# Hybrid encoder layer on one core: the first eight projection jobs reordered and split in halves, one weight difference moved to GpSimd

## The chip, the cores and the metric

The kernel runs on one core of a Trainium2 chip. The metric is device time in microseconds (us) of that core for one launch. Engines are called PE (matmul), DVE (vector), ACT (scalar), POOL (GpSimd) and SP (the engine that issues nearly all DMAs); each works through its own instructions strictly in the order in which the program lists them, and they meet only through semaphores.

## The reference, cut to what matters

One encoder layer is applied to two groups of 512 tokens of width 1024. After a norm, one matrix `w_in` (1024 x 1792) gives q, k, v, the input `xr` of a recurrence (512 channels) and its gate (512 channels). Attention runs on q, k, v; the recurrence runs over `xr`; both are joined by `w_out`, and 16 experts follow.

```python
h = _rmsnorm(x, norm1_g)
proj = jnp.einsum('bsd,de->bse', h, w_in)
q, k, v, xr, gate = jnp.split(proj, [...], axis=-1)
xc = _centred_dwconv(xr, conv_w, conv_b)
h_lru = (_rglru_direction(xc, ..., False) + _rglru_direction(xc, ..., True))
lru_out = h_lru * jax.nn.gelu(gate, approximate=True)
mixed = jnp.concatenate([attn_out, lru_out], axis=-1)
x = x + jnp.einsum('bse,ed->bsd', mixed, w_out)
return x + _expert_choice_moe(_rmsnorm(x, norm2_g), ...)
```

In `_rglru_direction` two block-diagonal products with sigmoids (`r`, `i`) give `a = exp(log_a)` and `mult * i * xc`, and a scan along the tokens, once in each direction, gives the result.

## The kernel before, in words

Every product is made of three matmuls of fp32r parts: high times high, low times high, high times low (`product`). A high part is an ACT copy (`..._hi`), a low part is a DVE subtraction (`..._lo`).

The tokens come as eight blocks of 128 (`x_nat`, blocks 0 to 3 of the first sequence, 4 to 7 of the second). Each is squared and summed (ACT), scaled (DVE), turned by eight PE transposes into banks 4 to 7, and split into `hT_hi` (ACT) and `hT_lo` (DVE). The 1792 columns of `w_in` come as seven groups of 256 (`GROUPS`): 0 and 1 for `xr`, 2 to 4 for q, k, v, 5 and 6 for the gate. A group is four jobs, so there are 28 (`ORDER`), each of which fills one of banks 0 to 3. In the `xr` and gate groups a job is 128 channels of one sequence: 24 matmuls of 512 columns; jobs 0 and 1 of a group are the first sequence. In the q, k, v groups it is two token blocks: 48 matmuls of 256 columns. Job n waits until job n-4 has been taken out of its bank (`evacuated`).

One list, `steps`, written out by the program, is walked by PE, ACT and DVE alike: each does its share of a step and waits by semaphore for the others'. So the place of a step in the list fixes what stands ahead of it on each of the three engines. For each job n the list holds: the matmuls (`project`), a `scan` if one is due, the copy of job n-1 out of its bank (`empty`), the split of a weight group (`w_hi` on ACT, `w_lo` on DVE) if one is due, and then what `LRU_AT[n]` holds.

`LRU_AT` places the recurrence. It goes over four tiles of 128 channels, `ct` 0 to 3: `conv` (DVE, then the splits `xc_hi`, `xc_lo`, `bd_hi`, `bd_lo`), `gates` for direction 0 and 1 (12 PE matmuls each, then sigmoids `rt` and `ib` on ACT), `decay` (six ACT exponentials and tanh; two DVE products), `scan` (DVE, with ACT roots in it, ending in `lru_out`). Two waits tie tile `ct` to `ct - 1`:

```python
                if ct or d:
                    pe.wait_ge(sigm_done, 4 * ct + 2 * d)     # gates on PE
...
                if ct:
                    act.wait_ge(scan_done, ct)                # ahead of ib on ACT
```

So the gates of direction 1 of a tile wait until `ib` of direction 0 has been made, and that waits until the scan of the tile before has ended. `LRU_AT` also holds the work that prepares q and k for attention (`prepare`: `square`, `sum`, `rstd`, `rotate`, `norm`, `hi`, `lo`), from job 16 on (`PREP_FROM`). `square(b)` on ACT waits for `sum(b-1)` on DVE, since there is one buffer `qk_sq`. The rotations need tables (`cos_sin`, `gains`) that SP loads and POOL multiplies out (`tab`).

After job 27 comes attention: 64 slots, in each of which PE makes one block of scores, DVE a row maximum, ACT an exponential, POOL a scaling (`prob`), and then transposes and products. From slot 34 on ACT and DVE also split the weights `w_out` (`wo_hi`, `wo_lo`, 12 halves, of the first six of its eight row tiles), and ACT and POOL split `lru_out` (`mixL_hi`, `mixL_lo`). Then come the output projection, the routing, and the experts, which take over half of the span.

Of the kernel before, what the change touches and what calls it, by code (L numbers as in the profile page):

```python
# [22 lines left out]
F32 = mybir.dt.float32  # L23
# [15 lines left out]
def layer_program(nc, x0, x1, norm1_g, w_in, q_norm_g, k_norm_g, conv_w, conv_b, lru_w_r, lru_b_r,  # L39
# [80 lines left out]
    x_norm = at("x_norm", SM + 20 * K, [P, 2, D], F32)  # L120
    junk = at("junk", SM + 28 * K, [P, D], F32)
# [91 lines left out]
    xn_ready, xt_done, ht_hi_done, ht_lo_done = sem("xn_ready"), sem("xt_done"), sem("ht_hi_done"), sem("ht_lo_done")  # L213
    wraw_loaded, whi_done, wlo_done = sem("wraw_loaded"), sem("whi_done"), sem("wlo_done")
# [25 lines left out]
    wo_hi_done, wo_lo_done = sem("wo_hi_done"), sem("wo_lo_done")  # L240
# [23 lines left out]
    ORDER = [(g, j) for g in range(3) for j in range(JOBS)]  # L264
# [152 lines left out]
    def _(sp):  # L417
# [15 lines left out]
        for b in range(NB):  # L433
            src = (x0 if b < BPS else x1)[0, (b % BPS) * P:(b % BPS + 1) * P, :]
            sp.dma_start(x_nat[:, b, :], src).then_inc(x_loaded[b], 16)
            if b == 0:
                sp.dma_start(g1b[:, :], norm1_g[0:1, :].to_broadcast([P, D])).then_inc(g1_loaded, 16)
            if b == 1:
                for at_row, rows_in in rows:
                    sp.dma_start(vec_rows[at_row:at_row + rows_in.shape[0], :], rows_in).then_inc(vec_loaded, 16)  # L440
            if b == BPS - 2:
                load_w(0)
# [10 lines left out]
        for g in range(1, NG):  # L453
            sp.wait_ge(wlo_done, g)
# [4 lines left out]
            if g == NG - 2:  # L459
# [76 lines left out]
    def _(pool):  # L536
# [125 lines left out]
    def _(act):  # L662
# [36 lines left out]
        for step in steps:  # L699
            kind, arg = step[0], step[1:]  # L700
            if kind in ("sum_squares", "normalise"):
                b = arg[0] + (kind == "normalise")
                if b < NB:

                    act.wait_ge(x_loaded[b], 16)
                    act.activation(junk[:, :], x_nat[:, b, :], ACT.Square, accum_out=sumsq1[:, b:b + 1]).then_inc(sumsq_ready, 1)
                    act.wait_ge(sumsq_ready, b + 1)
                    act.activation(root1[:, b:b + 1], sumsq1[:, b:b + 1], ACT.Sqrt, scale=1.0 / D, bias=eps).then_inc(root_ready, 1)
                if b >= 2:
                    b -= 2  # L710
                    for h in range(2):
                        act.wait_ge(xt_done, 2 * b + h + 1)
                        act.activation(hT_hi[:, 4 * h:4 * h + 4, b * P:(b + 1) * P],
                                       bank[:, 4 + 2 * (b % 2) + h, :].rearrange("p (k t) -> p k t", k=4), ACT.Copy).then_inc(ht_hi_done, 1)
            elif kind == "w_hi":
                g, = arg
                act.wait_ge(wraw_loaded, 16 * (g + 1))
                if g >= 2:
                    act.wait_ge(proj_done, LAST_OF[g - 2] + 1)
                act.activation(w_hi[:, g % 2, :, :], w_raw[:, :, :], ACT.Copy).then_inc(whi_done, 1)  # L720
# [210 lines left out]
    def _(pe):  # L931
# [28 lines left out]
        for step in steps:  # L960
            kind, arg = step[0], step[1:]
            if kind == "normalise":
                b, = arg
                if b == NB:
                    continue
# [3 lines left out]
                for h in range(2):  # L969
# [3 lines left out]
                    ins.then_inc(xt_done, 1)  # L973
            elif kind == "vectors":
                pe.wait_ge(vec_loaded, 5 * 16)
                pe.transpose(bank[:, 0, 0:44], vec_rows[:, :], ident[0:44, 0:44]).then_inc(vec_t, 1)
                pe.wait_ge(vec_copied, 1)
            elif kind == "project":
# [3 lines left out]
                if g == 0 and j % 2 == 0:  # L982
                    pe.wait_ge(ht_lo_done, BPS * (j + 2))
                if n == FIRST_OF[g]:
                    pe.wait_ge(wlo_done, g + 1)
# [193 lines left out]
    def _(dve):  # L1179
# [15 lines left out]
        def prepare(kind, n=0):  # L1195
# [349 lines left out]
```

## Time and profile before

| what | value |
|---|---|
| median of 3 runs | 1080.12 us (1079.93 to 1083.85) |
| the profiled execution | 1081.51 us, its span 1079.7 us |
| PE, share of the span | 92% |
| DVE, ACT, POOL | 75%, 66%, 31% |
| first matmul of a job; last of job 27 | 24.78 us; 217.1 us |

The span runs from the first to the last instruction; 1.8 us lie around it. All that the change touches lies ahead of 350 us. Times below are us from the start of the span. A busy PE is not PE at its peak, since matmuls overlap: the distance from one start to the next is what a matmul costs.

### The profile page before, as it was taken

To read this page: it belongs to the slowest core of one execution; us is meant where nothing else is said; L and a number is where in the kernel's file an instruction comes from. 1 tells how busy PE (TensorE), PEld (TensorE's weight loads), DVE (VectorE), ACT (ScalarE), POOL (GpSimd) and SP (SyncE) were. 2 spreads that over 40 slices of the span, in tenths; PEclk is the share of its full clock that TensorE was granted. 3 is DMA by queue.
4 is the path that set the end of the run, shared out by engine and by line. 5 is a ranking of instruction groups with operands and counts; after the bars stand their busy time and mean duration, and the time that the engine had idled before them with its cause. 6 is when DMAs were issued, how large, how long until landed. Compare 5 with 4: busy or idle time off the path is not lost.

```text
span 1079.7 us, 14786 instructions
## 1 busy us (share of the span) xinstructions
PE 991.9 (92%) x4935; PEld 824.2 (76%) x4935; DVE 813.7 (75%) x1030; ACT 708.3 (66%) x931; POOL 336.0 (31%) x190
## 2 busy tenths in 40 slices
PE   3999999978899999934999999999999999999995
PEld 3789997866766788833788888888888888888874
DVE  5658789867798322263898889988898889888883
ACT  6367767566798211141898777877797778877773
POOL 0000040065366000041064346533663356413320
PEclk9999999999999999966999999999999999999997
DMA  6111101000301543386899999999999999999851
GB/s 247 51 45 45 44 13 40 1 1 1 117 1 61 197 155 118 117 318 233 312 381 387 386 393 399 383 390 393 390 392 383 386 392 403 385 383 373 310 167 28
DMA packets 75232, 248.95 MB, mean 231 GB/s; under 512 B 9356, under 2 KB 16568, under 8 KB 75192
## 3 DMA queue, kind: packets, MB, share of 16 engines
q1 hardware_dynamic: 70584, 231.64, 56.0%
q0 software_dynamic: 4608, 16.78, 6.2%
q8 instruction: 24, 0.39, 0.2%
q14 instruction: 16, 0.13, 0.0%
HBM read 231.63 MB, written 16.78 MB: 230 GB/s over the span
## 4 chain that ended last, share of the span: by engine, by line
PE 77%; DVE 10%; ACT 7%; issue 3%; DMA 1%; SPq 0%; POOL 0%; ACTq 0%; POOLq 0%
PE bank L934 23%; PE bank L936 23%; PE bank L935 23%; PE bank L940 5%; DVE e_lo L1460 2%; ACT e_hi L865 2%; PE bank L1094 1%; PE bank L1057 1%; PE bank L1058 1%; ACT prob L825 1%; DMA x_nat<-in_x_prompt_dram 1%; DVE probT_lo L1398 1%; DVE row_stat L1386 1%; DVE top_idx L1445 1%; ACT probT_hi L818 1%
## 5 line engine op out<-in xcount | busy, mean ns | idle before, releaser
L934 PE MATMUL bank<-e_hi,xsT_hi 128*128 128x512 f32 x512 | 201.7, 394 | 1.6 <-DVE xsT_lo L1465 1.4
L936 PE MATMUL bank<-e_hi,xsT_lo 128*128 128x512 f32 x512 | 199.8, 390 | 0.0
L935 PE MATMUL bank<-e_lo,xsT_hi 128*128 128x512 f32 x512 | 199.8, 390 | 0.0
L639 POOL COPY idx_now<-idx_all 128x1 uint32 (+1 forms) x16 | 157.0, 9811 | 28.1 <-DMA y_dram<-ys,idx_now 28.1
L865 ACT ACTIVATE e_hi<-raw_gate 128x1024 fp32r<-128x1024 f32 x128 | 134.6, 1060 | 35.3 <-PE bank L936 33.8
L1460 DVE TENSOR_TENSOR e_lo<-raw_down,e_hi 128x1024 fp32r<-128x1024 f32 x128 | 146.9, 1220 | 2.4 <-ACT e_hi L865 0.6
L1460 DVE TENSOR_TENSOR e_lo<-raw_up,e_hi 128x1024 fp32r<-128x1024 f32 x128 | 146.7, 1219 | 1.4 <-ACT e_hi L865 1.3
L1460 DVE TENSOR_TENSOR e_lo<-raw_gate,e_hi 128x1024 fp32r<-128x1024 f32 x122 | 141.2, 1219 | 4.6 <-ACT e_hi L865 4.6
L865 ACT ACTIVATE e_hi<-raw_up 128x1024 fp32r<-128x1024 f32 x128 | 126.4, 1055 | 1.7 <-PE bank L936 0.3
L865 ACT ACTIVATE e_hi<-raw_down 128x1024 fp32r<-128x1024 f32 x128 | 125.2, 1060 | 1.1 <-PE bank L936 0.9
L934 PEld LDWEIGHTS bank<-e_hi,xsT_hi 128*128 128x128 f32 x512 | 96.5, 189 | 22.3 <-DVE xsT_lo L1465 1.8
L936 PEld LDWEIGHTS bank<-e_hi,xsT_lo 128*128 128x128 f32 x512 | 96.4, 188 | 20.2
L935 PEld LDWEIGHTS bank<-e_lo,xsT_hi 128*128 128x128 f32 x512 | 96.6, 189 | 19.4
L934 PE MATMUL bank<-e_hi,hidT_hi 128*128 128x512 f32 x256 | 103.7, 405 | 4.9 <-DVE e_lo L1460 3.3
L936 PE MATMUL bank<-e_hi,hidT_lo 128*128 128x512 f32 x256 | 100.4, 392 | 0.0
L935 PE MATMUL bank<-e_lo,hidT_hi 128*128 128x512 f32 x256 | 100.3, 392 | 0.0
L652 POOL COPY idx_now<-idx_all 128x1 uint32 x12 | 13.8, 1151 | 212.3 <-PE bank L940 212.3
L643 POOL DMA_INDIRECT y_dram<-ys,idx_now x16 | 45.7, 2854 | 77.8 <-ACT ys L880 66.8
L870 ACT ACTIVATE hidT_hi<-bank 128x512 fp32r<-128x512 f32 x32 | 17.4, 595 | 78.4 <-PE bank L940 78.4
L613 POOL TENSOR_SCALAR prob<-prob,row_stat 128x512 f32<-128x512 f32 x64 | 46.4, 725 | 58.2 <-DVE row_stat L1395 58.0
L934 PEld LDWEIGHTS bank<-e_hi,hidT_hi 128*128 128x128 f32 x256 | 48.4, 189 | 20.6 <-DVE e_lo L1460 8.9
L934 PE MATMUL bank<-hT_hi,w_hi 128*128 128x512 f32 x128 | 51.7, 404 | 8.2 <-DVE hT_lo L1264 6.1
(217 smaller groups left out, 2086.4 us busy)
## 6 DMA issues: line engine op xcount, KB each, us to landing
raw_gate<-in_exp_w_gate_dram SPq DMA_DIRECT2D x64, 1024.0 KB, 10.7
raw_up<-in_exp_w_up_dram SPq DMA_DIRECT2D x64, 1024.0 KB, 8.3
raw_down<-in_exp_w_down_dram SPq DMA_DIRECT2D x64, 1024.0 KB, 7.1
w_raw<-in_w_in_dram SPq DMA_DIRECT2D x7, 1024.0 KB, 5.2
wo_raw<-in_w_out_dram SPq DMA_DIRECT2D x8, 512.0 KB, 4.3
y_dram<-x SPq DMA_DIRECT2D x8, 512.0 KB, 5.5
h_rows<-h SPq DMA_DIRECT2D x8, 512.0 KB, 3.3
x_nat<-in_x_prompt_dram SPq DMA_DIRECT2D x4, 512.0 KB, 5.9
```

The costliest lines, as they stand in the source:

```text
L613: pool.tensor_scalar(prob[:, u % PROB_SLOTS, :], prob[:, u % PROB_SLOTS, :], row_stat[:, 2, u:u + 1], 1.0, ALU.mult, ALU.mult).then_inc(pr ...
L639: pool.tensor_copy(idx_now[:, 2:3], idx_all[:, bass.ds(e, 1)] if not isinstance(e, int) else idx_all[:, e:e + 1]).then_inc(idx_copied, 1)
L643: pool.indirect_dma_start(y, bass.IndirectOffsetOnAxis(ap=idx_now[:, 2:3], axis=0), ys[:, :], None, compute_op=ALU.add).then_inc(scattered ...
L652: pool.tensor_copy(idx_now[:, parity:parity + 1], idx_all[:, bass.ds(e + (parity + 4), 1)]).then_inc(idx_copied, 1)
L818: act.activation(probT_hi[:, t % BPS, :], bank[:, 2 + t % BPS, :], ACT.Copy).then_inc(probT_hi_done, 1)
L865: act.activation(e_hi[:, (8 * m + j) % SPLIT, :], raw[:, j // 2, j % 2, :], ACT.Copy).then_inc(row_hi, inc)
L870: act.activation(out[:, 4 * h:4 * h + 4, :], bank[:, 6 + h, :].rearrange("p (k t) -> p k t", k=4), ACT.Copy).then_inc(out_done, 1)
L934: pe.matmul(out, l_hi, r_hi, start=first, stop=False)
L935: pe.matmul(out, l_hi, r_lo, start=False, stop=False)
L936: return pe.matmul(out, l_lo, r_hi, start=False, stop=last)
L940: ins = pe.transpose(bank[:, out_bank, i * P:(i + 1) * P], piece, ident[:, :])
L1460: dve.tensor_tensor(e_lo[:, slot, :], raw[:, j // 2, j % 2, :], e_hi[:, slot, :].bitcast(F32), ALU.subtract).then_inc(row_lo, inc)
```

## The change

The jobs of groups 0 and 1 are taken by sequence: (0,0), (0,1), (1,0), (1,1), then (0,2), (0,3), (1,2), (1,3). The weights of group 0 are loaded right behind the second token block, in two halves of the rows (`w0_loaded`), and split in halves. Group 1 has its own buffer `w1_raw`. Jobs 0, 1 and 4 are done in two halves of their tokens (`project_half`: matmuls of 256 columns, one half as soon as its two blocks are there); jobs 2 and 3 in two halves of the contraction (`project_part`), each half between the blocks of the second sequence. The five small DMAs of `vec_rows` move behind the load of group 1.

In `LRU_AT` the recurrence starts at job 5 in place of 3, so that all its steps lie two jobs later; `PREP_FROM` stays 16. The split of group 2 moves from job 4 to job 6, the others stay at 8, 12, 18, 20. The tables are loaded once two tiles are through `conv` (they lie over the first two tiles of `xr_pad`), behind the third block-diagonal load in SP's queue. `rotate` also waits for all four `bd_lo`. Of the low parts of `w_out` in attention 12 go from DVE to POOL.

```diff
-    ORDER = [(g, j) for g in range(3) for j in range(JOBS)]
+    ORDER = [(g, 2 * half + j) for half in range(2) for g in range(2) for j in range(2)]
+    ORDER += [(2, j) for j in range(JOBS)]
...
-    steps = [("sum_squares", 0)]
-    for b in range(NB + 1):
-        steps.append(("normalise", b))
-        if b == BPS - 2:
-            steps.append(("w_hi", 0))
-        if b == BPS - 1:
-            steps += [("w_lo", 0), ("vectors",)]
-        if b in (BPS - 1, BPS + 1):
-            steps.append(("project", (b - BPS + 1) // 2))
+    HALF = S // 2
+    steps = [("square_x", 0), ("norm_x", 0), ("square_x", 1), ("norm_x", 1), ("turn_x", 0), ("turn_x", 1),
+             ("hi_x", 0), ("lo_x", 0), ("w_hi", 0, 0), ("w_lo", 0, 0), ("hi_x", 1), ("lo_x", 1), ("w_hi", 0, 1), ("w_lo", 0, 1),
+             ("project_half", 0, 0)]
+    for b in range(2, BPS):
+        steps += [("square_x", b), ("norm_x", b), ("turn_x", b)]
+        if b == 2:
+            steps.append(("project_half", 1, 0))
+    steps += [("hi_x", 2), ("lo_x", 2), ("vectors",), ("hi_x", 3), ("lo_x", 3), ("project_half", 0, 1), ("project_half", 1, 1),
+              ("w_hi", 1), ("w_lo", 1)]
+    for i, b in enumerate(range(BPS, NB)):
+        steps += [("square_x", b), ("norm_x", b), ("project_part", 2 + i // 2, i % 2), ("turn_x", b)]
+        if i:
+            steps += [("hi_x", b - 1), ("lo_x", b - 1)]
+        if i == 2:
+            steps += [("empty", 0), ("empty", 1)]
+    steps += [("project_half", 4, 0), ("hi_x", NB - 1), ("lo_x", NB - 1), ("project_half", 4, 1), ("empty", 2), ("empty", 3)]
     steps.append(("softplus",))
     LRU_AT = {}
     for ct in range(CT):
-        c = 3 + 4 * ct
+        c = 5 + 4 * ct
         for n, step in ((c + 1, ("gates", ct, 0)), (c + 2, ("gates", ct, 1)), (c + 3, ("decay", ct)),
                         (c + 3, ("conv", ct + 1)), (c + 4, ("scan", ct))):
             if step != ("conv", CT):
                 LRU_AT.setdefault(n, []).append(step)
-    LRU_AT.setdefault(3, []).append(("conv", 0))
+    LRU_AT.setdefault(5, []).append(("conv", 0))
...
-        if n >= 2:
+        if n >= 5:
             steps.append(("project", n))
         first = [step for step in LRU_AT.get(n, []) if step[0] in ("scan",)]
         steps += first
-        if n:
+        if n >= 5:
             steps.append(("empty", n - 1))
-        for w in range(1, NG):
-            if n == max(FIRST_OF[w - 1], LAST_OF[w - 2] + 1 if w >= 2 else 0):
+        for w in range(2, NG):
+            if n == max(FIRST_OF[w - 1], LAST_OF[w - 2] + 1):
...
+        load_x(0)
+        sp.dma_start(g1b[:, :], norm1_g[0:1, :].to_broadcast([P, D])).then_inc(g1_loaded, 16)
+        load_x(1)
+        first = w_in[0, :, GROUPS[0][2]:GROUPS[0][2] + GW].rearrange("(k p) n -> p k n", p=P)
+        for part in range(2):
+            ks = slice(part * KC // 2, (part + 1) * KC // 2)
+            sp.dma_start(w_raw[:, ks, :], first[:, ks, :]).then_inc(w0_loaded[part], 16)
+        for b in range(2, BPS):
+            load_x(b)
+        sp.dma_start(w1_raw[:, :, :], w_in[0, :, GROUPS[1][2]:GROUPS[1][2] + GW].rearrange("(k p) n -> p k n", p=P)).then_inc(w1_loaded, 16)
+        for at_row, rows_in in rows:
+            sp.dma_start(vec_rows[at_row:at_row + rows_in.shape[0], :], rows_in).then_inc(vec_loaded, 16)
+        for b in range(BPS, NB):
+            load_x(b)
         sp.wait_ge(pool_ready, 5)
         load_bd(0)
...
-            sp.wait_ge(xc_done, CT)
+            sp.wait_ge(xc_done, 2)
...
-        for g in range(1, NG):
-            sp.wait_ge(wlo_done, g)
+        for g in range(2, NG):
+            if g == 2:
+                sp.wait_ge(w0_lo_done, 2)
+            else:
+                sp.wait_ge(wlo_done, g - 1)
             load_w(g)
             if 1 <= g - 1 < CT:
                 sp.wait_ge(bd_lo_done, g - 1)
                 load_bd(g - 1)
-            if g == NG - 2:
+            if g == 4:
                 load_tables()
...
-            elif kind == "split_lo" and n >= 2 * WO_EARLY:
+            elif kind == "split_lo" and n < 2 * WO_EARLY:
+                k, cols = n // 2, slice(n % 2 * D // 2, (n % 2 + 1) * D // 2)
+                pool.wait_ge(wo_hi_done, n + 1)
+                pool.tensor_tensor(wo_lo[k][:, cols], wo_raw[k][:, cols], wo_hi[k][:, cols].bitcast(F32), ALU.subtract).then_inc(wo_lo_pool, 1)
+            elif kind == "split_lo":
...
+            elif kind == "w_hi" and len(arg) == 2:
+                part = arg[1]
+                ks = slice(part * KC // 2, (part + 1) * KC // 2)
+                act.wait_ge(w0_loaded[part], 16)
+                act.activation(w_hi[:, 0, ks, :], w_raw[:, ks, :], ACT.Copy).then_inc(w0_hi_done, 1)
...
+            elif kind == "project_half":
+                n, half = arg
+                seq, j = divmod(ORDER[n][1], 2)
+                pe.wait_ge(ht_lo_done, BPS * (2 * seq + half + 1))
+                if n >= 4:
+                    pe.wait_ge(*evacuated(n - 4))
+                tok, ch = slice(half * HALF, (half + 1) * HALF), slice(j * P, (j + 1) * P)
+                for k in range(KC):
+                    if half == 0 and n == 0 and k % 4 == 0:
+                        pe.wait_ge(w0_lo_done, k // 4 + 1)
+                    src = slice(seq * S + half * HALF, seq * S + (half + 1) * HALF)
+                    ins = product(bank[:, n % 4, tok], w_hi[:, 0, k, ch], w_lo[:, 0, k, ch], hT_hi[:, k, src], hT_lo[:, k, src],
+                                  k == 0, k == KC - 1)
+                if half:
+                    ins.then_inc(proj_done, 1)
+            elif kind == "project_part":
+                n, part = arg
+                j = ORDER[n][1]
+                pe.wait_ge(wlo_done, 1)
+                ch = slice(j * P, (j + 1) * P)
+                for k in range(part * KC // 2, (part + 1) * KC // 2):
+                    ins = product(bank[:, n, :], w_hi[:, 1, k, ch], w_lo[:, 1, k, ch], hT_hi[:, k, 0:S], hT_lo[:, k, 0:S],
+                                  k == 0, k == KC - 1)
+                if part:
+                    ins.then_inc(proj_done, 1)
...
+                dve.wait_ge(bd_lo_done, CT)
...
-                dve.wait_ge(xr_out, JOBS * (ct // 2) + 3 + ct % 2)
+                dve.wait_ge(xr_out, ORDER.index((ct // 2, 2 + ct % 2)) + 1)
...
-            elif kind == "split_lo":
-                if n < 2 * WO_EARLY:
-                    split_wo_lo(n // 2, n % 2)
```

## Rows read from the trace of the kernel before

**Rows 1.** Stages: length, busy us (x instructions) by engine, granted clock, DMA share, GB/s.
```profile
42.77:167.70 124.93, 124.62 (x816) 114.25 (x816) 96.19 (x122) 82.37 (x82) 13.01 (x13) 1.00 0.14 40
...
300.00:350.00 50.00, 46.46 (x243) 33.97 (x242) 44.99 (x97) 43.88 (x103) 32.13 (x37) 1.00 0.08 29
```

**Rows 2.** Chain that ended last, 126 to 170 us: start, us, what.
```profile
126.85 0.24 PE bank L936
...
129.75 1.28 ACT L765
...
138.21 0.95 ACT xc_hi L746
...
140.41 2.27 DVE mult L1347 x2
...
143.93 2.35 DVE ib L1356 x2
...
147.43 2.86 DVE ib L1356 x2
...
151.93 1.12 ACT ib L756
...
153.74 0.70 issue
...
167.55 2.30 DVE w_lo L1283
```

**Rows 3.** Timeline of PE: start, us, engine, line, operation, out<-in.
```profile
62.05 0.40 PE L934 MATMUL bank<-hT_hi,w_hi 128*128 128x512 f32 x1
...
67.50 0.39 PE L934 MATMUL bank<-xc_hi,bd_hi 128*128 128x512 f32 x1
...
70.08 0.39 PE L936 MATMUL bank<-xc_hi,bd_lo 128*128 128x512 f32 x1
...
86.95 0.39 PE L934 MATMUL bank<-xc_hi,bd_hi 128*128 128x512 f32 x1
...
95.50 0.39 PE L934 MATMUL bank<-xc_hi,bd_hi 128*128 128x512 f32 x1
```

**Rows 4.** Timeline of ACT, one split of a weight group.
```profile
56.24 1.90 ACT L720 ACTIVATE w_hi<-w_raw 128x2048 fp32r<-128x2048 f32 x1
```

**Rows 5.** Timeline of DVE: one convolution, two products of `decay`.
```profile
50.47 0.81 DVE L1327 TENSOR_SCALAR xc<-xr_pad,vecs 128x1024 f32<-128x1024 f32 x1
51.32 3.93 DVE L1329 SCALAR_TENSOR_TENSOR xc<-xr_pad,vecs,xc 128x1024 f32<-128x1024 f32 x3
...
169.75 2.48 DVE L1342 TENSOR_TENSOR ib<-ib,xc 128x1024 f32<-128x1024 f32 x2
```

**Rows 6.** Timelines of the head: the second and fourth block, first job.
```profile
11.10 1.97 PE L971 MATMUL bank<-ident,x_norm 128*128 128x128 f32 x8 [0.81 <-DVE x_norm L1276]
...
19.76 1.29 DVE L1264 TENSOR_TENSOR hT_lo<-bank,hT_hi 128x512 fp32r<-128x512 f32 x2 [1.46 <-ACT hT_hi L713]
...
24.78 0.77 PE L934 MATMUL bank<-hT_hi,w_hi 128*128 128x512 f32 x1 [4.19 <-DVE hT_lo L1264]
```

**Rows 7.** Timeline of PE behind a wait; idle time before it in brackets.
```profile
169.88 0.50 PE L934 MATMUL bank<-hT_hi,w_hi 128*128 128x512 f32 x1 [2.15 <-DVE w_lo L1283]
...
174.53 0.43 PE L935 MATMUL bank<-hT_lo,w_hi 128*128 128x512 f32 x1
```

**Rows 8.** Timeline of POOL: its first work behind the last projection job.
```profile
217.28 1.38 POOL L564 MEMSET v_hi<- 128x1536 f32 x1 [63.38 <-PE bank L936]
```

**Rows 9.** Lines of the attention stage: x count, busy us, mean ns | idle before.
```profile
L1369 DVE TENSOR_TENSOR wo_lo<-wo_raw,wo_hi 128x512 fp32r<-128x512 f32 x12 | 9.1, 761 | 0.0
```

**Rows 10.** Timelines of POOL and DVE in attention.
```profile
300.20 1.29 POOL L609 TENSOR_TENSOR mixL_lo<-lru_out,mixL_hi 128x512 fp32r<-128x512 f32 x1
...
310.93 1.72 POOL L609 TENSOR_TENSOR mixL_lo<-lru_out,mixL_hi 128x512 fp32r<-128x512 f32 x1
...
310.68 0.82 DVE L1369 TENSOR_TENSOR wo_lo<-wo_raw,wo_hi 128x512 fp32r<-128x512 f32 x1
```

More of the change, by code:

```diff
@@ L431, in load_w, with load_x @@
             sp.dma_start(w_raw[:, :, :], w_in[0, :, col:col + GW].rearrange("(k p) n -> p k n", p=P)).then_inc(wraw_loaded, 16)
-        for b in range(NB):
+        def load_x(b):
             src = (x0 if b < BPS else x1)[0, (b % BPS) * P:(b % BPS + 1) * P, :]
             sp.dma_start(x_nat[:, b, :], src).then_inc(x_loaded[b], 16)
[L436 to L442, printed above, removed]
+        load_x(0)
[12 more added lines that the diff above has]
+            load_x(b)
         sp.wait_ge(pool_ready, 5)
@@ L700, in _ @@
             kind, arg = step[0], step[1:]
[L701 to L714, printed above, removed]
+            if kind == "square_x":
+                b, = arg
+                act.wait_ge(x_loaded[b], 16)
+                act.activation(junk[:, :], x_nat[:, b, :], ACT.Square, accum_out=sumsq1[:, b:b + 1]).then_inc(sumsq_ready, 1)
+                act.wait_ge(sumsq_ready, b + 1)
+                act.activation(root1[:, b:b + 1], sumsq1[:, b:b + 1], ACT.Sqrt, scale=1.0 / D, bias=eps).then_inc(root_ready, 1)
+            elif kind == "hi_x":
+                b, = arg
+                for h in range(2):
+                    act.wait_ge(xt_done, 2 * b + h + 1)
+                    act.activation(hT_hi[:, 4 * h:4 * h + 4, b * P:(b + 1) * P],
+                                   bank[:, 4 + 2 * (b % 2) + h, :].rearrange("p (k t) -> p k t", k=4), ACT.Copy).then_inc(ht_hi_done, 1)
+            elif kind == "w_hi" and len(arg) == 2:
[3 more added lines that the diff above has]
+                act.activation(w_hi[:, 0, ks, :], w_raw[:, ks, :], ACT.Copy).then_inc(w0_hi_done, 1)
@@ L715, in _ @@
             elif kind == "w_hi":
                 g, = arg
-                act.wait_ge(wraw_loaded, 16 * (g + 1))
+                if g == 1:
+                    act.wait_ge(w1_loaded, 16)
+                else:
+                    act.wait_ge(wraw_loaded, 16 * (g - 1))
                 if g >= 2:
                     act.wait_ge(proj_done, LAST_OF[g - 2] + 1)
-                act.activation(w_hi[:, g % 2, :, :], w_raw[:, :, :], ACT.Copy).then_inc(whi_done, 1)
+                act.activation(w_hi[:, g % 2, :, :], (w1_raw if g == 1 else w_raw)[:, :, :], ACT.Copy).then_inc(whi_done, 1)
@@ L981, in _ @@
                 what, c0, _ = GROUPS[g]
[L982 to L985, printed above, removed]
+                if g > 1 and n == FIRST_OF[g]:
+                    pe.wait_ge(wlo_done, g)
                 if n >= 4:
@@ new lines, in _ @@
+                dve.wait_ge(root_ready, b + 1)
+                dve.reciprocal(rstd1[:, b:b + 1], root1[:, b:b + 1]).then_inc(rstd_ready, 1)
+                dve.wait_ge(rstd_ready, b + 1)
+                if b >= 2:
+                    dve.wait_ge(xt_done, 2 * (b - 1))
+                dve.scalar_tensor_tensor(out=x_norm[:, b % 2, :], in0=x_nat[:, b, :], scalar=rstd1[:, b:b + 1],
+                                         in1=g1b[:, :], op0=ALU.mult, op1=ALU.mult).then_inc(xn_ready, 1)
+            elif kind == "lo_x":
+                b, = arg
+                for h in range(2):
+                    dve.wait_ge(ht_hi_done, 2 * b + h + 1)
+                    out = hT_lo[:, 4 * h:4 * h + 4, b * P:(b + 1) * P]
+                    dve.tensor_tensor(out, bank[:, 4 + 2 * (b % 2) + h, :].rearrange("p (k t) -> p k t", k=4),
+                                      hT_hi[:, 4 * h:4 * h + 4, b * P:(b + 1) * P].bitcast(F32),
+                                      ALU.subtract).then_inc(ht_lo_done, 1)
+            elif kind == "w_lo" and len(arg) == 2:
+                part = arg[1]
+                ks = slice(part * KC // 2, (part + 1) * KC // 2)
+                dve.wait_ge(w0_hi_done, part + 1)
+                dve.tensor_tensor(w_lo[:, 0, ks, :], w_raw[:, ks, :], w_hi[:, 0, ks, :].bitcast(F32), ALU.subtract).then_inc(w0_lo_done, 1)
@@ L1280, in _ @@
             elif kind == "w_lo":
                 g, = arg
[L1282 to L1283 removed]
+                dve.wait_ge(whi_done, g)
+                dve.tensor_tensor(w_lo[:, g % 2, :, :], (w1_raw if g == 1 else w_raw)[:, :, :], w_hi[:, g % 2, :, :].bitcast(F32),
                                   ALU.subtract).then_inc(wlo_done, 1)
```

46 lines of the change are left out of this document (15 added, 31 removed).

## The prediction

> **What bounds the kernel now.** I read the stages first, then the chain of waits, then the timelines of the engines. In the stages, PE is busy for 124.62 of the 124.93 us from the third job on [rows 1], which looks like a PE bound. The reader should not stop there: the chain that ended last leaves PE at 127.09 and does not come back to it until w_lo is done at 169.85 [rows 2]. In between it runs through ACT and DVE: sigmoids, `decay`, `conv`, `scan`, the sigmoid `ib` behind the scan, the rotations, `w_lo`. So two chains are level. PE's is a sum of matmuls. The other is the recurrence, tile by tile, since the gates of direction 1 wait for `ib` of direction 0, and that for the scan of the tile before. The timeline of PE then gives the sizes.
>
> A job of `xr` or the gate costs 5.45 us (62.05 to 67.50), the gates of one direction 2.81 (67.50 to 70.08 and one more matmul of 0.23), a job of q, k, v 5.74 (86.95 to 95.50 less the gates between them) [rows 3]. A tile has four jobs and two gates. From the end of one tile's gates of direction 1 to where PE reaches the next one's there are four jobs and one gate: 4 x 5.74 + 2.81 = 25.8 us. The recurrence needs, from the end of gates at 127.09 to the end of the scan at 151.93, 24.8 us, of which 0.5 is a scan pair that ran 2.86 where its twin took 2.35 [rows 2]; so 24.3, then `ib` 1.1 and 0.2 until PE starts: 25.6. The two chains match within 0.2 us. Whatever is put into the recurrence's chain is therefore a stall of PE, almost one for one.
>
> **The head.** This is where the change gains. The second block is turned at 13.07, as before [rows 6]. DVE's subtraction takes 1.29 a block [rows 6], of which the last half, 0.7, can only follow the last transpose; a half split of weights now stands ahead on both engines (half of 1.90 and of 2.30 [rows 2, 4]), in part under the transposes. I take 14.8 for the first half job (13.8 to 15.9). Then come five jobs, 27.25; six more blocks turned, at half of 1.97 each once PE is at full clock, 5.9; an estimated 1.7 while PE waits for the splits of blocks 2 and 3, which queue on ACT and DVE behind the weights'; and 1.7 for the slow clock at the start (below). Job 4 ends at 51.4. Before, five jobs end at 62.05 - 2.81 = 59.2. The gain is 7.9 us. Only the third block's load moves behind group 0's weights; PE has half a job to do by then, so it is costed at nothing.
>
> But the recurrence does not start earlier. Its first `conv` needed the third job and now needs the fifth, and its gates stand behind job 6. The gates (0,1) end at 51.4 + 3 x 5.45 + 2 x 2.81 = 73.4. Before it was 70.3 [rows 3]: 3.1 later, with 70 (no waits, full clock) to 77 as bounds.
>
> **What the shift by two jobs puts into the chain.** The weight splits stay at jobs 8, 12, 18 and 20 and the rotations at 16 and 17, so other steps now stand behind them.
>
> Tiles 0 and 1: at jobs 8 and 12 the split stands ahead of `decay` and `conv`; before it stood at the gates of the next tile, where ACT waited for the scan anyway. ACT reaches its table load 2.66 after the gates [rows 2]; now `w_hi` comes first and ends at 4.56. On DVE follow `w_lo` 2.30, two products 2.48, `conv` 4.78 [rows 5]: `xc` is done at 14.1, where `xc_hi` started at 138.21 - 127.09 = 11.1. That is 3.0 more, and 24.3 becomes 27.3. PE, there at 25.8, waits until 28.6: 2.8 for tile 1, 2.3 for tile 0, which has no q, k, v job (0.5) to copy out. The gates end at 73.4 + 28.1 + 2.8 = 104.3, then at 104.3 + 28.6 + 2.8 = 135.7. Before: 127.1.
>
> Tile 2: at job 16 two sums and rotations now stand on DVE between `xc_lo` and the scan, at (167.55 - 153.74)/4 = 3.45 each. The scan part starts at 13.3 + 6.9 = 20.2 after the gates and takes 11.5 - 0.5 = 11.0 [rows 2]: 31.2. And ACT now has, ahead of the sigmoids of gates (3,0), `square(3)`, which waits for DVE's `sum(2)`, which stands behind that scan: 0.7 each (the sum at 153.74 [rows 2], the square taken as equal), a copy 0.5 (estimate), `w_hi` 1.9, a table 1.3, two sigmoids 2.2, 0.2 to PE. So the gates (3,1) start 38.7 behind those of tile 2, and PE has waited 38.7 - 25.8 = 12.9 for them. They end at 135.7 + 38.7 + 2.8 = 177.2; before at 151.93 + 1.1 + 0.2 + 2.8 = 156.0. The 2.15 us wait for `w_lo` of group 5 [rows 7] is gone, as that is done under this wait.
>
> The end: jobs 20 to 23 fill the four banks in 21.8. Job 24 needs job 20's bank, whose gelu needs the scan of tile 3, and that now stands at job 21, behind `rstd`, `w_hi`(6) and `decay`: two sigmoids 2.2, a table and a root 1.6, a copy 0.5, `w_hi` 1.9, a table 1.3, `decay` 6.5 (7.2 from the table load's end to `xc_hi` [rows 2], less about 0.6 for `bd_hi` in it), 14.0 in all; the scan 11.0; gelu about 0.6: 25.6 behind the gates. Another 3.8 wait. Then four jobs 21.8 and 16 transposes 1.9: the projections end at 177.2 + 25.6 + 23.7 = 226.5. Before, POOL was released by their last at 217.3 [rows 8]. That is 9.2 later.
>
> The clock: behind the 2.15 us wait, 13 matmuls took 4.65 us (169.88 to 174.53), where 13 x 0.227 would be 2.95; in the middle they came 0.43 apart, the 1.2 GHz level [rows 7]. That is 1.7 lost. I charge it to the 12.9 and the 3.8 wait, 3.4; the waits of 2.3 and 2.8 may cost up to 1.4 each, which I leave to the range, and nothing at all is the other bound.
>
> **Tables and waits.** The tables are loaded behind the third block-diagonal load, some 20 us behind the gates (1,1): 125. POOL's 13.0 us [rows 1] ends near 140, and the first rotation is due at 135.7 + 13.3 = 149. The cost is nothing; without that cover it would go one for one into the scan. `bd_lo_done` is DVE's own, made a step before.
>
> **Attention.** DVE gives up 9.1 us, 12 x 0.76 [rows 9]. POOL is busy for 32.1 of the 50 us from 300 to 350 [rows 1] and gets 12 subtractions. The nearest row is its own `mixL_lo`, 1.29 to 1.72 [rows 10]: 47.6 to 52.7 of 50. Behind them on POOL queues `prob`, and behind that PE's transposes. PE is busy for 46.5 of the 50, so no more than 3.5 can be gained; at 52.7 it is 2.7 lost. ACT, at 43.9, keeps its work. I take a gain of 1.
>
> POOL's subtraction took 1.29 alone, and 1.72 while DVE's `wo_lo`, itself 0.82, ran beside it [rows 10]. The Trainium skill, SBUF — State Buffer, Who interferes with whom, states that a DVE instruction with two inputs in SBUF contends with a GpSimd instruction that reads SBUF; by that rule the moved work takes its own contender away, POOL stays at 47.6, and the sum would be nearer a gain of 3.5 than of 1, 1089.5 in place of 1092, within the forecast's own range.
>
> **The sum.** 9.2 + 3.4 - 1.0 = 11.6 on the profiled 1081.5 is 1093.1. That execution is 1.4 above the median of the runs, so 1092 us. Its own range is 1084 to 1103: the head 3.4 less to 3.6 more, the clock 3.4 less to 2.8 more, attention 2.5 less to 3.7 more, not all on one side.
>
> **Rivals.**
> PE stays the bound (faster). Then the 7.9 of the head is kept, the wait of 2.15 and its 1.7 go, and attention gives 1: 1081.5 - 12.7 - 1.4 = 1067. For it: PE busy at 124.62 of 124.93. Against it: it holds only while a tile's chain, gates to scan, stays under about 24.5 us. It is 24.3 now, and program order puts 3.0 and 6.9 into it. Chance 0.08.
>
> The splits of weights cost nothing (same mechanism, smaller). If only the rotations stretch the chain, 5.1 is saved: 1087; with the head at its early end, 1083, within measurement. For it: ACT and DVE have idle time in each tile. Against: it lies behind the split, not ahead. Chance 0.15, about two thirds of it within 0.5%.
>
> POOL becomes the bound in attention. At 1.72 each it is at 52.7 of 50, and two subtractions fall into one slot in places: 3.7 over the forecast, and one slow clock of 1.7: 1097. For it: 1.72 was measured. Against it: the rows show 1.72 only beside a DVE `wo_lo`, and those are gone. The Trainium skill, GPSIMD Engine Reference, Engine selection, speaks against this move: a two-input elementwise operation belongs on VectorE, GpSimd being about twice as slow. The trace agrees, 1.29 to 1.72 against 0.76. Chance 0.12.
>
> **Chances.** The forecast has 0.65. I call within 0.5% (5.4 us) no change, about what a measurement of this kernel can tell. Slower: 0.65 + 0.12 + 0.05 less a little for the forecast's lower end, 0.80; same 0.12; faster 0.08. The range runs from the smaller stretch to the forecast's upper end, 1082 to 1103, and leaves out the faster case and the tails.
>
> **What the changed profile would show.** PE's first product near 15, and job 4's last near 51. Waits of PE for `ib` ahead of gates (1,1), (2,1) and (3,1), the last over 10 us; a wait for the gelu ahead of job 24. On DVE the first two rotations ahead of the third `lru_out`. POOL's first work behind the jobs near 227 to 230, where it was 217.3. POOL nearly full from slot 36 on. The prediction is wrong if PE reaches the gates without waiting, that is, if the scans end earlier than these sums, or if the head gains over 15 us.

## The result, and the profile after

The changed kernel takes 1092.97 us (median of five executions, 1090.17 to 1097.69), the kernel before 1080.12 (of five too): a ratio of 1.0116, with a 95% interval of 1.0097 to 1.0135. Run again beside the experiments it took 1092.63, ratio 1.0111 (1.0096 to 1.0125). It is slower, by some 12 us. The execution that was profiled first is the slowest of its five, 1097.69 us with a mean granted clock of 0.958; two of the five had 0.965 and took 1090.2 and 1090.3. Where a size depends on that, the profile of the second run, e8 (span 1093.2, clock 0.959), stands beside it.

The waits of PE up to 240 us, in the changed kernel (columns: what waited, for whom, us in total, times, longest):

```profile
PE bank L968 <- ACT ib L790: 16.8, 3, 12.4
PE bank L1003 <- DVE x_norm L1323: 8.9, 2, 8.1
PE bank L968 <- ACT gate_now L768: 3.4, 1, 3.4
PE bank L968 <- DVE hT_lo L1330: 3.3, 2, 1.7
```

Three waits for `ib` and one for a gelu (`gate_now`): in the kernel before, PE waited there only 2.15 us for `w_lo` [rows 7] and 0.3 for one `ib`. The first two waits for `ib`, ahead of gates (1,1) and (2,1), are 1.9 and 2.4 long, the third 12.4. What the third waited for is on the timelines of DVE and ACT:

```profile
154.03 1.02 DVE L1281 TENSOR_TENSOR swapped<-qkv,tab 128x256 f32<-128x256 f32 x4
...
157.48 1.02 DVE L1281 TENSOR_TENSOR swapped<-qkv,tab 128x256 f32<-128x256 f32 x4
...
160.21 2.35 DVE L1405 SCALAR_TENSOR_TENSOR mult<-mult,rt 128x1024 f32<-128x1024 f32 x2
...
169.68 1.22 DVE L1416 TENSOR_TENSOR lru_out<-ib,ib 128x1024 f32<-128x1024 f32 x1
170.82 0.81 DVE L1258 TENSOR_REDUCE qk_stat<-qk_sq 128x10 f32<-128x640 f32 x1
```
```profile
171.72 0.74 ACT L697 ACTIVATE qk_sq<-qkv 128x640 f32<-128x640 f32 x1 [6.96 <-DVE qk_stat L1258]
...
172.84 1.90 ACT L754 ACTIVATE w_hi<-w_raw 128x2048 fp32r<-128x2048 f32 x1
174.76 1.28 ACT L786 ACT_TABLE_LOAD   x1
...
177.07 1.11 ACT L790 ACTIVATE ib<-bank,vecs 128x1024 f32<-128x1024 f32 x1
```

Two rotations, 3.45 us apart, stand between the convolution and the third scan; they began with their sums at 153.30, and the scan's first product starts at 160.21. After the scan ACT still has a square (held 6.96 us by the sum behind the scan), a weight split and a table load before it comes to `ib`. PE comes back at half speed:

```profile
178.32 0.76 PE L968 MATMUL bank<-xc_hi,bd_hi 128*128 128x512 f32 x1 [12.41 <-ACT ib L790]
178.88 0.63 PE L969 MATMUL bank<-xc_lo,bd_hi 128*128 128x512 f32 x1
...
183.57 0.63 PE L968 MATMUL bank<-hT_hi,w_hi 128*128 128x512 f32 x1
```

The starts are 0.43 apart, the 1.2 GHz level, and the twelve products of the gates take 5.3 us; before, gates took 2.81 [rows 3]. The stages of the changed kernel show where the lower level was granted (length, busy us by engine, granted clock, DMA share, GB/s):

```profile
24.00:32.00 8.00, 6.29 (x41) 6.03 (x39) 6.01 (x8) 5.55 (x9) 0.00 (x0) 0.79 0.12 41
132.00:140.00 8.00, 5.57 (x23) 4.45 (x22) 3.44 (x3) 1.60 (x2) 4.94 (x12) 0.79 0.39 129
164.00:188.00 24.00, 11.59 (x46) 9.44 (x46) 16.29 (x25) 11.82 (x15) 0.00 (x0) 0.72 0.15 44
204.00:216.00 12.00, 8.57 (x26) 6.53 (x25) 10.38 (x15) 5.67 (x13) 0.00 (x0) 0.72 0.01 1
240.00:256.00 16.00, 13.04 (x57) 9.95 (x58) 11.08 (x25) 10.77 (x26) 10.29 (x17) 0.79 0.00 1
```

The projections end where POOL is released, before at 217.28 [rows 8]:

```profile
236.01 1.38 POOL L588 MEMSET v_hi<- 128x1536 f32 x1 [95.29 <-PE bank L970]
...
366.22 0.26 POOL L646 MEMSET aff_pad<- 128x192 f32 x1
```

From there to `aff_pad` behind the last unit of attention are 130.2 us; before they were 132.5 (349.77 - 217.28). So the projections end 18.7 later in this execution, the attention is 2.3 shorter, and that is the difference of the spans, 16.2, within 0.3. In e8 it is 15.9 and 2.3.

The marks of all kernels follow. A tile's mark is the start of its second `ib`, right behind its gates of direction 1; the prediction's ends of gates are put on the same scale with the 1.2 us that lie between the two in the kernel before (70.3 and 71.53).

| kernel | tile 0 | tile 1 | tile 2 | tile 3 | projections' end | attention | time, ratio to before |
|---|---|---|---|---|---|---|---|
| before | 71.5 | 99.5 | 128.1 | 157.3 | 217.3 | 132.5 | 1080.1 |
| predicted | 74.6 | 105.5 | 136.9 | 178.4 | 226.5, with the clock 229.9 | 131.5 | 1092 |
| after | 77.6 | 108.3 | 141.1 | 184.8 | 236.0 | 130.2 | 1093.0, 1.0116 |
| after again (e8) | 74.7 | 105.5 | 138.3 | 182.1 | 233.2 | 130.2 | 1092.6, 1.0111 |
| e1 rotations later | 77.2 | 109.5 | 140.7 | 169.3 | 222.2 | 133.5 | 1085.8, 1.0040 |
| e2 splits beside the gates | 75.0 | 103.6 | 132.2 | 179.2 | 227.6 | 129.4 | 1089.9, 1.0085 |
| e3 both | 75.1 | 103.8 | 132.4 | 165.4 | 214.5 | 133.5 | 1080.6, 0.9992 |
| e4 `wo_lo` on DVE | 75.6 | 106.4 | 137.7 | 181.3 | 231.3 | 131.1 | 1099.6, 1.0171 |
| e5 before, `wo_lo` on POOL | 71.2 | 99.2 | 127.8 | 157.0 | 216.9 | 129.2 | 1077.0, 0.9968 |
| e6 wait filled | 75.7 | 106.5 | 137.8 | 179.1 | 229.2 | 129.4 | 1089.9, 1.0097 |
| e7 | 74.9 | 103.5 | 132.1 | 160.7 | 220.0 | 130.1 | 1082.1, 1.0019 |
| e9 | 74.7 | 103.3 | 131.9 | 160.6 | 208.7 | 140.9 | 1080.6, 0.9997 |
| e10 | 75.7 | 104.3 | 132.9 | 161.5 | 214.6 | 131.0 | 1076.9, 0.9957 |
| e11 tables late | 77.6 | 109.5 | 140.8 | 189.6 | 239.7 | 130.0 | 1099.6, 1.0169 |

The marks come from one profiled execution each, the times are medians.

### The profile page after: what moved, and what is told of

Same layout as the page of the kernel before. It is cut to its first block, busy times and chain, and to the rows that moved or that the text cites. A ratio compares the mean times of both kernels' runs of the same rounds, so it can differ in the third digit from the quotient of the medians.

```text
span 1095.9 us, 14940 instructions
## 1 busy us (share of the span) xinstructions
PE 999.2 (91%) x5007; PEld 835.2 (76%) x5007; DVE 806.3 (74%) x1019; ACT 710.1 (65%) x933; POOL 338.5 (31%) x202
## 4 chain that ended last, share of the span: by engine, by line
PE 73%; DVE 12%; ACT 8%; issue 4%; DMA 1%; POOL 1%; ACTq 0%; SPq 0%; DVEq 0%; POOLq 0%
PE bank L968 22%; PE bank L970 21%; PE bank L969 21%; PE bank L974 6%; DVE e_lo L1515 2%; DVE ib L1414 2%; ACT e_hi L899 2%; PE bank L1152 1%; PE bank L1115 1%; PE bank L1116 1%; DVE ib L1409 1%; ACT prob L859 1%; DVE xc L1387 1%; ACT w_hi L754 1%; ACT ib L790 1%
## 5 line engine op out<-in xcount | busy, mean ns | idle before, releaser
L667 POOL COPY idx_now<-idx_all 128x1 uint32 (+1 forms) x16 | 157.0, 9812 | 27.6 <-DMA y_dram<-ys,idx_now 27.6
L1515 DVE TENSOR_TENSOR e_lo<-raw_gate,e_hi 128x1024 fp32r<-128x1024 f32 x122 | 141.1, 1216 | 4.9 <-ACT e_hi L899 4.9
L968 PE MATMUL bank<-e_hi,hidT_hi 128*128 128x512 f32 x256 | 103.8, 405 | 4.8 <-DVE e_lo L1515 3.2
L968 PE MATMUL bank<-hT_hi,w_hi 128*128 128x512 f32 (+1 forms) x152 | 58.1, 382 | 6.7 <-ACT gate_now L768 3.4
L1453 DVE TENSOR_TENSOR probT_lo<-bank,probT_hi 128x512 fp32r<-128x512 f32 x64 | 43.8, 686 | 21.4 <-ACT probT_hi L852 21.1
```

The lines of the kernel that those rows point to most:

```text
L667: pool.tensor_copy(idx_now[:, 2:3], idx_all[:, bass.ds(e, 1)] if not isinstance(e, int) else idx_all[:, e:e + 1]).then_inc(idx_copied, 1)
L968: pe.matmul(out, l_hi, r_hi, start=first, stop=False)
L1453: dve.tensor_tensor(probT_lo[:, t % BPS, :], bank[:, 2 + t % BPS, :], probT_hi[:, t % BPS, :].bitcast(F32), ALU.subtract).then_inc(probT_l ...
L1515: dve.tensor_tensor(e_lo[:, slot, :], raw[:, j // 2, j % 2, :], e_hi[:, slot, :].bitcast(F32), ALU.subtract).then_inc(row_lo, inc)
```

## The experiments

The theory: the recurrence's chain is level with PE's, and each step that program order puts into it delays PE. The rivals: the recurrence is simply two jobs later, whatever stands in it; the clock makes the loss, not the waits; POOL bounds the attention.

### e1, e2, e3: the rotations and the splits taken out of the chain

```diff
# e1 and e3
-    PREP_FROM = 4 + 4 * CT - 4
+    PREP_FROM = 6 + 4 * CT - 4
# e2 and e3
-            if n == max(FIRST_OF[w - 1], LAST_OF[w - 2] + 1):
+            if n == {2: 6, 3: 7, 4: 11, 5: 18, 6: 19}[w]:
```

In e1 and e3 the splits `hi` and `lo` of the last blocks of q and k move by one job only, so that they still fit in the list. "The sixth group" in the expectations is group 6.

> The changed kernel with every step that prepares q and k (squares, sums, rotations, norms) two jobs later, so that the first rotations stand behind scan 2 again. Theory (the steps that stand in the recurrence chain set the end): TensorE's wait of 12.4 us ahead of the fourth tile's second gates shrinks to under 2, and the half-speed products behind it go; the wait ahead of job 24 grows from 3.4 to 4 to 6, because two rotations now fall between those gates and scan 3; together 8 to 13 us less than the changed kernel, about 1080 to 1085. Rival (the recurrence simply starts two jobs later, whatever stands in it): within 3 us of the changed kernel.

> The changed kernel with the splits of the weight groups 3, 4 and 6 moved from ahead of decay to ahead of a tile's second gates, where ScalarE waits for TensorE. Theory (steps in the chain): the waits of 1.9 and 2.5 us ahead of the second and third tile's second gates go, with the half-speed stretch behind the latter, and the wait ahead of job 24 loses 1 to 2; the wait of 12.4 stays. 5 to 9 us less than the changed kernel, about 1084 to 1088. Rival (the splits hide anyway and the two waits come from the head or the clock): within 2 us of the changed kernel.

> The two edits of the runs beside it together. Theory (steps in the chain): no wait of TensorE over 1 us ahead of any second gates, only one ahead of job 24; 14 to 20 us less than the changed kernel, about 1073 to 1079, so under the kernel before by what the head and the attention gained. Rival (the chain is bound by something else): no less than the better of the two alone.

e1 took 1085.8 us, ratio 1.0040 (1.0022 to 1.0058); e2 1089.9, 1.0085 (1.0066 to 1.0103); e3 1080.6, 0.9992 (0.9979 to 1.0005). In e1 the waits of PE up to 240 us are

```profile
PE bank L968 <- ACT gate_now L768: 6.0, 1, 6.0
PE bank L968 <- ACT ib L790: 4.3, 2, 2.4
```

The wait of 12.4 is gone, the two shorter ones (which the splits cause) are there, and the fourth tile follows the third by 28.6 us in place of 43.7. In e2 it is the other way round: one wait for `ib` is left,

```profile
PE bank L968 <- ACT ib L790: 12.5, 1, 12.5
```

and tiles 0 to 2 are 28.6 apart, where the kernel before has 28.0 and 28.6. In e3 no wait for `ib` is left. That speaks against the rival of the mere shift, which had e1 and e2 within 3 and 2 us of the changed kernel and e3 no better than the better of the two. For e2 it is the trace that speaks: its interval overlaps the changed kernel's. That the splits cost time shows in time as well between e1 and e3, whose intervals lie apart.

All the same, each gained less than expected (7 for 8 to 13, 3 for 5 to 9, 12 for 14 to 20), and the traces show where it went. In e2 and e3 the split of group 6, moved to job 19, came before its weights had arrived (ACT of e2, then of e3):

```profile
176.39 1.92 ACT L754 ACTIVATE w_hi<-w_raw 128x2048 fp32r<-128x2048 f32 x1 [6.61 <-DMA w_raw<-in_w_in_dram]
```
```profile
162.59 1.92 ACT L754 ACTIVATE w_hi<-w_raw 128x2048 fp32r<-128x2048 f32 x1 [3.08 <-DMA w_raw<-in_w_in_dram]
```

ACT stood 6.6 and 3.1 us for the transfer, with the sigmoids of gates (3,1) queued behind it. That was the edit's own new wait, and PE's wait ahead of job 24, which was to lose 1 to 2 us in e2, grew from 3.4 to 5.1. And in e1 and e3 the attention is 3.3 longer than in the changed kernel: q and k are ready later, and PE waits 3.1 and 3.2 for turned queries.

### e4 and e5: the low parts of the output weights

e4 undoes that part in the changed kernel; e5 does it alone in the kernel before (the same lines with the other sign); `split_wo_lo` is DVE's, and the cut lines give PE the other engine's semaphore to wait for:

```diff
-            elif kind == "split_lo" and n < 2 * WO_EARLY:
-                pool.wait_ge(wo_hi_done, n + 1)
-                pool.tensor_tensor(wo_lo[k][:, cols], wo_raw[k][:, cols], wo_hi[k][:, cols].bitcast(F32), ALU.subtract).then_inc(wo_lo_pool, 1)
...
+            elif kind == "split_lo":
+                if n < 2 * WO_EARLY:
+                    split_wo_lo(n // 2, n % 2)
```

> The changed kernel with the twelve low parts of the output weights back on VectorE, in attention. The prediction had their move at a gain of 1.0 us, the two profiles beside each other make it 2.3: so 1 to 2.5 us slower than the changed kernel, about 1094 to 1095.5, and the wo_lo copies on VectorE again beside the exponent chain. Rival (GpSimd becomes the bound in attention): 1 to 4 us faster than the changed kernel.

> The kernel before with one part of the change alone: the twelve low parts of the output weights in attention on GpSimd. The prediction had this part at 1.0 us, with bounds of 3.5 gained and 2.7 lost. The undone part in the run e4, beside executions of the changed kernel with the same granted clock (0.965: 1094.0 and 1094.6 against 1090.2 and 1090.3), makes it 3.8. If the larger number is right, about 1076 to 1077.5 where the kernel before has 1080.3; if the prediction's is, 1079 to 1080; if GpSimd becomes the bound, 1082 or more.

e4 took 1099.6, ratio 1.0171 (1.0145 to 1.0198), above the changed kernel's 1.0116 and 1.0111 by more than the expected 1 to 2.5 us. Its six executions spread from 1094.0 to 1101.5 with their clock; at 0.965 they took 1094.0 and 1094.6, and the changed kernel 1090.2 and 1090.3; at 0.958 they took 1101.4 to 1101.5, and the changed kernel 1097.7: some 4 us at either clock. e5 took 1077.0, ratio 0.9968 (0.9956 to 0.9980): 3.5 us gained, and the predicted 1.0 (0.9991) lies outside the interval.

The profiles show where the gain lies. From the start of the 34th of the 64 `prob` on POOL, behind which the `wo_lo` begin, to the start of the last, the kernel before takes 55.15 us and e5 51.84, e4 55.17 and the changed kernel 51.84, all at a granted clock of 1.00. Up to the 34th, the kernel before and e5 agree within 0.1. So the move is worth 3.3 us of attention in either kernel. DVE, without the twelve, has the row maxima ready sooner, and ACT waits for them 4.4 less ahead of its exponents (the kernel before, then e5; x count, busy us, mean ns, idle before):

```profile
L825 ACT ACTIVATE prob<-bank,row_stat 128x512 f32<-128x512 f32 x64 | 44.1, 690 | 10.1 <-DVE row_stat L1386 9.9
```
```profile
L829 ACT ACTIVATE prob<-bank,row_stat 128x512 f32<-128x512 f32 x64 | 44.3, 692 | 5.7 <-DVE row_stat L1390 5.5
```

PE's waits for exponents over the attention fall with it, from 5.9 in ten waits to 4.4 in five (the kernel before, then e5):

```profile
PE bank L1057 <- ACT prob L825: 5.9, 10, 2.5
```
```profile
PE bank L1064 <- ACT prob L829: 4.4, 5, 2.5
```

POOL takes on the work at less than its length, since its other instructions get shorter (the kernel before, then e5):

```profile
L613 POOL TENSOR_SCALAR prob<-prob,row_stat 128x512 f32<-128x512 f32 x64 | 46.4, 725 | 58.2 <-DVE row_stat L1395 58.0
L609 POOL TENSOR_TENSOR mixL_lo<-lru_out,mixL_hi 128x512 fp32r<-128x512 f32 x8 | 11.6, 1454 | 0.0
```
```profile
L617 POOL TENSOR_SCALAR prob<-prob,row_stat 128x512 f32<-128x512 f32 x64 | 44.2, 692 | 43.6 <-DVE row_stat L1399 43.5
L609 POOL TENSOR_TENSOR wo_lo<-wo_raw,wo_hi 128x512 fp32r<-128x512 f32 x12 | 15.5, 1289 | 0.0
L613 POOL TENSOR_TENSOR mixL_lo<-lru_out,mixL_hi 128x512 fp32r<-128x512 f32 x8 | 10.3, 1290 | 0.0
```

With DVE's `wo_lo` gone, `mixL_lo` takes 1.29 in place of 1.45 on the mean and `prob` 0.69 in place of 0.73. The twelve cost POOL 15.5 us and give back 3.5 of its own time (2.2 and 1.3). That fits the rule of the Trainium skill, SBUF — State Buffer, Who interferes with whom, by which the prediction worked out a gain near 3.5. How much of the kernel's gain comes by POOL's shorter instructions and how much by DVE's earlier row maxima, no run separates; that POOL's 3.5 is also what e5 gained is no evidence, as POOL is busy for longer in all.

POOL is busy for 44.6 of the last 50 us of e5's attention: near full, as foretold, but not the bound.

### e6: products of no use in the wait

```diff
+                if ct == CT - 1 and d:
+                    pe.wait_ge(*evacuated(20 - 4))
+                    for i in range(48):
+                        pe.matmul(bank[:, 20 % 4, :], hT_hi[:, i % KC, 0:P], hT_hi[:, i % KC, 0:S], start=i == 0, stop=i == 47)
                 if ct or d:
                     pe.wait_ge(sigm_done, 4 * ct + 2 * d)
```

> The changed kernel with 48 products of no use (0.23 us each, some 11 us) put into TensorE's wait of 12.4 us ahead of the fourth tile's second gates, into a bank that the next job overwrites. Nothing else changes. If the clock term of the prediction is right in kind, that is, if the idle wait is what brings the half-speed products behind it (they cost 2.7 us there), the gates behind the wait run at full speed and the kernel is 1.5 to 3 us faster than the changed one, about 1090 to 1091.5. Rival (the half-speed stretches come whatever TensorE does there): within 1 us of the changed kernel.

e6 took 1089.9 us, ratio 1.0097 (1.0083 to 1.0111). The interval overlaps those of the changed kernel, so the time alone doesn't settle it; the trace does. With PE busy through the wait, the stage that had 0.72 in the changed kernel has full clock:

```profile
164.00:188.00 24.00, 22.52 (x99) 18.25 (x98) 17.63 (x29) 16.76 (x17) 0.00 (x0) 1.00 0.14 44
```

and the fourth tile follows the third by 41.3 us, where the changed kernel has 43.7 in both profiles. So 2.5 us of that interval are clock. The twelve products behind the wait take 2.8 us in e6; where the wait is idle they take 5.3 (the changed kernel, e8, e2), 5.2 (e4) and 4.7 (e11). e6's profile has full clock from 24 to 32 and from 132 to 140 us too, which the edit does not touch, so its lower time is not all the edit's.

### e7, e9, e10: in search of an order that keeps the head's gain

e7 is e3 with the third and fourth rotations behind scan 3 and the split of group 6 at job 22 (`6: 22` in the line of e3 above). e9 is e7 with that split between scan 3's roots and the first gelu. e10 is e3 with the same place for it:

```diff
# e7 and e9
-        prepare_at(PREP_FROM + b // 2, ("square", b))
+        prepare_at(PREP_FROM + 3 * (b // 2), ("square", b))
-        prepare_at(PREP_FROM + b // 2, ("sum", b), ("rotate", b))
+        prepare_at(PREP_FROM + 3 * (b // 2), ("sum", b), ("rotate", b))
# e9 and e10, ahead of ("empty", n - 1)
+        if n == 21:
+            steps += [("w_hi", 6), ("w_lo", 6)]
```

> The run e3 with two more moves: the sixth group's split from job 19, where its transfer was waited for, to job 22, and the third and fourth rotations (2 times 3.45 us) from ahead of scan 3 to behind it. If the chain of the recurrence still sets the end of the projections, TensorE's wait of 7.1 us ahead of job 24 goes below 1 and the end is 4 to 8 us earlier than in e3: 1073 to 1077, under the kernel before. Rival: VectorE's work behind scan 3 then holds the start of the attention, and what the projections gain is given back: within 2 us of e3, 1079 to 1082.

> The run e7 with the sixth group's split moved from job 22 to between scan 3's square roots and the first gelu, where ScalarE waits for the scan. In e7 TensorE waited 12.1 us for that split, not for the chain. If that wait is what held e7, it goes to 1 to 2 us, the projections end near 209 to 212 instead of 220, and the kernel takes 1072 to 1077. Rival (VectorE's preparation of q and k holds the start of the attention): the projections end earlier and the first exponents do not, 1080 to 1082.

> The same place for the sixth group's split, but all four rotations ahead of scan 3 as in e3. TensorE's wait ahead of job 24 is then set by VectorE (rotations, scan, then the split): 4 to 6 us in place of 7.1, and the attention starts with the wait of 3 us for turned queries that e1 and e3 show: 1076 to 1079. If the rotations ahead of scan 3 cost nothing, it is as fast as e9.

e7 took 1082.1, ratio 1.0019 (1.0010 to 1.0028). It landed next to the rival's numbers, but not by the rival's way: job 24 waited for the split, which ran behind the two rotations,

```profile
PE bank L968 <- DVE w_lo L1341: 12.1, 1, 12.1
```

e9 takes that wait away (1.8 us left), the projections end at 208.7, 8.5 before the kernel before, and the time is 1080.6, ratio 0.9997 (0.9982 to 1.0012). Here the rival holds. All of the gain is given back at the start of the attention, PE waiting for turned keys (6.9 of the 8.9 below) and POOL for its first exponents (the waits of PE, then the timeline of POOL):

```profile
PE bank L976 <- DVE kT L1313: 8.9, 2, 6.9
```
```profile
224.19 0.69 POOL L643 TENSOR_SCALAR prob<-prob,row_stat 128x512 f32<-128x512 f32 x1 [12.77 <-DVE row_stat L1452]
```

e10, with the rotations ahead of scan 3 again, waits 5.7 for the split and ends its projections at 214.6, 5.8 later than e9, and yet takes 1076.9, ratio 0.9957 (0.9940 to 0.9974): q and k are nearly ready when the attention can start, which takes 131.0 in place of 140.9. It beats both kernels, as e5 does. The two intervals overlap, so which is better isn't settled, and no run shows that the reordered head gains anything beyond what the `wo_lo` gain alone.

### e11: the tables loaded late again

```diff
-            sp.wait_ge(xc_done, 2)
+            sp.wait_ge(xc_done, CT)
```

> The changed kernel with the rotation tables' load waiting for the last tile's convolution again, as in the kernel before. The prediction took the earlier load to cost nothing and to be hidden. With the first two rotations ahead of scan 2, their tables now come after the convolution (about 150 us) by the transfer and GpSimd's 6 to 13 us of spreading them: the first rotation starts 5 to 13 us later, with it scan 2 and the fourth tile's second gates, and the kernel is 5 to 13 us slower than the changed one, 1098 to 1106. Rival (the tables were not needed so early): within 2 us of the changed kernel.

1099.6, ratio 1.0169 (1.0150 to 1.0187), 6.6 us above the changed kernel. DVE waits for the table, and PE's wait for the third `ib` grows from 12.4 to 18.2 (POOL, then DVE of e11):

```profile
154.61 1.14 POOL L576 COPY gains<-gains 128x16 f32<-128x16 f32 x8 [152.77 <-DMA gains<-in_k_norm_g_dram]
```
```profile
159.42 1.03 DVE L1281 TENSOR_TENSOR swapped<-qkv,tab 128x256 f32<-128x256 f32 x4 [5.61 <-POOL tab L584]
```

DVE's wait of 5.6 us goes about one for one into PE's (5.8 more; the fourth tile follows the third by 48.8 us for 43.7). The earlier load hid them all: in the changed kernel the tables were done at 140.7 and the first rotation came at 154.03.

## Why the prediction was right or wrong

The time was right, 1092 for 1093, and so was its mechanism. Two of its terms were mis-sized, in opposite directions.

**The head** came out as forecast. First half job at 14.40 (forecast 14.8), the fifth job's last product at 51.4 in e8 (51.4), tile 0's mark at 74.7 in e8 (74.6). In the first profile the same code is 2.8 later. Its waits are the same as in e8 (8.9 for `x_norm`, 3.3 for `hT_lo`, each in two waits); what differs is PE's speed. In the first half job all 24 products start 0.21 apart there, while in e8 the last nine start 0.12 apart: 5.28 us for 4.40, and the eight transposes behind it 1.23 for 0.79. The 48 products from 26.8 us on take 7.32 for 5.83 in e8; there the granted clock is 0.79 from 24 to 32 us, and 1.00 in e8. Together that is the 2.8.

**Splits ahead of `decay`.** Waits of 2.3 and 2.8 were forecast, 1.9 and 2.4 measured; tile 1 follows tile 0 by 30.8 (30.9). e2 shows the cause: with the splits beside the gates it is 28.6.

**Rotations ahead of scan 2.** 12.9 forecast, 12.4 measured, 41.3 from tile 2 to tile 3 without the clock's part (e6), for 41.5. Shown by e1, and each item in the list behind the scan is on ACT's timeline.

**The stall of job 24.** 3.8 forecast, 3.4 measured.

**The tables** cost nothing, as forecast, and e11 puts their cover at 5.6 us. The prediction did not work out this price; it said "one for one".

**The clock was the first term that missed.** "I charge it to the 12.9 and the 3.8 wait, 3.4." Beyond the forecast's 226.5, e8 ends its projections 6.7 later: 1.4 between tiles 1 and 2 (behind a wait of 2.4), 2.2 between tiles 2 and 3, 3.0 behind tile 3. All three lie at stretches of lower clock, so the clock cost about 6.7, just over the range's upper end of 6.2 (3.4 + 2.8). The error was to take one stretch's 1.7 [rows 7] for any wait: all twelve products behind the long wait ran at half speed (5.3 for 2.8), and the slow products behind the gelu went on for about 6 us, 2.8 more than at full speed. The 1.4 behind the wait of 2.4 was left to the range, and it came.

**The attention was the other term that missed.** "I take a gain of 1." The move gives 3.3 of attention, and e5 gains 3.5 in all. The step that failed is the choice of price: between POOL at 47.6 and at 52.7 of 50 I took a point between, although the row with 1.72 was one beside a DVE `wo_lo` [rows 10], and the change removes just that; POOL came out at 44.6. The prediction's bound of 3.5, from PE's busy time, came near, but not for its reason: the 277 matmuls of that stretch kept PE busy for 52.5 us before and 50.5 in e5, so the busy time was no floor. (The changed kernel's own attention is only 2.3 shorter than before: 1.0 of the 3.3 is lost ahead of the 34th `prob`, which comes 77.7 us behind the projections' end in place of 76.7; its stretch at 0.79 from 240 to 256 us lies there.) The rival of POOL as the bound is refuted by e4 and e5.

In e8's profile the misses are 3.3 too little clock and 1.3 too little gain (2.3 for 1.0). They leave 2.0: the span is 13.5 longer than before, where the sum had 11.6. The medians, with a clock of 0.962 where e8's profile has 0.959, differ by 12.0 and 12.9. So that the time came out within 1 us is partly luck.

**The other rivals.** That PE stays the bound is refuted by the waits. That the splits cost nothing is refuted by the two waits that e2 and e3 take away. What no rival held: taking all delays out of the chain does not win the head's 7.9 either. e9 ends its projections 8.5 us earlier than before, and the attention can't use it.

## What to carry to other kernels

When a reorder moves one chain's start, write down each in-order engine's steps between two points of the chain before and after: a step that stood under a wait may now stand in the chain, and where two chains are level it costs its full length. Give each such step a place where its engine waits anyway, but look also at its transfer (e2, e3) and at who needs its result (e7). And before paying for an earlier end of a stage, see that the next stage's inputs are ready by then.

## What the runs showed of the hardware

The same code runs with different granted clocks from execution to execution: the changed kernel took 1090.2 us at a mean clock of 0.965 and 1097.7 at 0.958. A wait of 1.71 us for `hT_lo`, at 25 to 27 us, was followed by half speed in one profile (0.79 from 24 to 32) and, 1.3 us earlier, by full speed in the next (1.00). PE kept busy with useless products had full clock where the idle wait had 0.72 (e6).

Moving twelve subtractions from DVE to POOL shortened POOL's other instructions: `mixL_lo` from 1454 to 1290 ns, `prob` from 725 to 692, in the kernel before against e5.
